# The causal mask of the two-tile score slots: added by VectorE in PSUM instead of by TensorE products

## The edit

In the slots with s = 0 TensorE forms no mask products; the last pass of the scores closes the accumulation and signals. VectorE adds `negm`'s triangle in PSUM to the two diagonal blocks of both heads (128 x 512 elements in all), waits for that, and takes the maximum in two operations: over 128 columns for query tile 0 and over 256 for tile 1. Columns 128 to 255 of tile 0, which before got -1e30, are read by nothing now. The slots with s = 1 and s = 2 keep their two mask products.

```diff
-                            nc.tensor.matmul(ps[:, b0 + a, c0:c0 + n],
-                                             hhi[rows, (p, 4 + p, p)[part], i * P:(i + 1) * P],
-                                             hlo[rows, (br, br, 2 + br)[part], 0:n],
-                                             start=part == 0 and i != 1, stop=False, skip_group_check=True)
+                            mm = nc.tensor.matmul(ps[:, b0 + a, c0:c0 + n],
+                                                  hhi[rows, (p, 4 + p, p)[part], i * P:(i + 1) * P],
+                                                  hlo[rows, (br, br, 2 + br)[part], 0:n],
+                                                  start=part == 0 and i != 1, stop=s == 0 and part == 2, skip_group_check=True)
...
-                for i in tiles_of(s):
-                    c0 = 256 if i == 1 else 0
+                if s:
+                    i = s + 1
                     for a in range(2):
-                        if i == 0:
-                            mm = nc.tensor.matmul(ps[:, b0 + a, 0:256], identb[:], negm[:], start=False, stop=True,
-                                                  skip_group_check=True)
-                        else:
-                            mm = nc.tensor.matmul(ps[:, b0 + a, c0 + i * P:c0 + (i + 1) * P], identb[:], negm[:, 0:P],
-                                                  start=False, stop=True, skip_group_check=True)
+                        mm = nc.tensor.matmul(ps[:, b0 + a, i * P:(i + 1) * P], identb[:], negm[:, 0:P],
+                                              start=False, stop=True, skip_group_check=True)
                 mm.then_inc(S["score"], 1)
...
                 if s == 0:
-                    v, n = ps[:, b0:b0 + 2, :].rearrange("p a (i c) -> p (a i) c", i=2), 4
+                    diag = ps[:, b0:b0 + 2, :].rearrange("p a (q c) -> p a q c", c=P)[:, :, 0:4:3, :]
+                    chain(V.tensor_tensor(diag, diag, negm[:, 0:P].rearrange("p (a q c) -> p a q c", a=1, q=1)
+                                          .broadcast_to([P, 2, 2, P]), ALU.add))
+                    first = att[:, 0, col:col + 4].rearrange("p (a i) -> p a i", i=2)
+                    V.tensor_reduce(first[:, :, 0], ps[:, b0:b0 + 2, 0:P], AX, ALU.max, negate=True)
+                    V.tensor_reduce(first[:, :, 1], ps[:, b0:b0 + 2, 2 * P:4 * P], AX, ALU.max, negate=True).then_inc(S["nmax"], 1)
                 else:
-                    v, n = ps[:, b0:b0 + 2, 0:(s + 2) * P], 2
-                V.tensor_reduce(att[:, 0, col:col + n], v, AX, ALU.max, negate=True).then_inc(S["nmax"], 1)
+                    V.tensor_reduce(att[:, 0, col:col + 2], ps[:, b0:b0 + 2, 0:(s + 2) * P], AX, ALU.max, negate=True
+                                    ).then_inc(S["nmax"], 1)
```

## What the kernel has to compute

```python
smask = (kpos <= tq[:, None])[:, :, None]
p_s = masked_softmax(jnp.einsum("bqgrd,bgqkd->bgrqk", q_r, k_g) * scale, smask)
o_s = jnp.einsum("bgrqk,bgqkd->bqgrd", p_s.astype(v_g.dtype), v_g)
...
wmask = (dist >= 0) & (dist < WINDOW) & (kpos_w >= 0)[None, :]
p_w = masked_softmax(jnp.einsum("bqgrd,bkgd->bgrqk", q_r, kb) * scale, wmask)
o_w = jnp.einsum("bgrqk,bkgd->bqgrd", p_w.astype(vb.dtype), vb)
```

## The kernel as it stood

| | before |
|---|---|
| median of 3 runs | 1335.97 us |
| profiled execution, its time | 1336.82 us |
| its span | 1335.1 us |
| PE (TensorE matmul) busy | 1325.4 us, 99% |
| DVE (VectorE) busy | 743.6 us, 56% |
| ACT (ScalarE) busy | 625.0 us, 47% |
| POOL (GpSimd) busy | 650.0 us, 49% |
| chain that ended last, PE's share | 95% |
| L1093, mask product, 256 columns | x32, median 278 ns |
| L1096, mask product, 128 columns | x96, median 219 ns |
| L2349, maximum | x48, 54.3 us, mean 1131 ns |

### One profiled run, no edit

One profiled execution on the slowest core, in us unless ns is written; L12 is line 12 of the kernel. 1 busy time (PEld: TensorE's weight loads), 2 busy tenths in 40 slices (PEclk: granted clock), 3 DMA queues, 4 the chain that ended last, 5 costly groups with the idle time before them and its releaser, 6 DMA issues.

```text
span 1335.1 us, 22359 instructions
## 1 busy us (share of the span) xinstructions
PE 1325.4 (99%) x8936; PEld 1166.7 (87%) x8936; DVE 743.6 (56%) x1434; ACT 625.0 (47%) x1223; POOL 650.0 (49%) x454
## 2 busy tenths in 40 slices
PE   8999999999999999999999999999999999999999
PEld 6888887778899889998879888887888998899987
DVE  5637777723876137771165387777248751477611
ACT  5563436636555225552335543467356542356511
POOL 4458307644454544554343663176435554354552
PEclk9999999999999999999999999999999999999999
DMA  7316300115333224333222352001233323334322
GB/s 169 127 37 161 96 17 1 33 41 94 95 96 116 98 88 114 108 96 118 87 84 79 75 157 77 1 2 33 64 96 92 98 95 111 95 96 120 103 88 86
DMA packets 176583, 114.91 MB, mean 86 GB/s; under 512 B 48224, under 2 KB 154976, under 8 KB 176480
## 3 DMA queue, kind: packets, MB, share of 16 engines
q1 hardware_dynamic: 174368, 113.22, 30.0%
q10 hardware_dynamic: 2112, 0.26, 0.1%
HBM read 109.80 MB, written 3.67 MB: 85 GB/s over the span
## 4 chain that ended last, share of the span: by engine, by line
PE 95%; DVE 2%; POOL 1%; issue 1%; DMA 1%; ACT 0%; SPq 0%; DVEq 0%
PE ps L796 35%; PE ps L1281 29%; PE ps L846 7%; PE ps L1182 7%; PE ps L1083 2%; PE ps L935 2%; PE ps L1126 2%; PE ps L1109 2%; PE ps L861 1%; PE ps L1135 1%; DMA x_tok<-in_x 1%; PE ps L915 1%; POOL arena L1917 1%; PE ps L1044 1%; PE ps L737 1%
## 5 line engine op out<-in xcount | busy, mean ns | idle before, releaser
L1820 POOL TENSOR_TENSOR w_lo<-w_raw,w_hi 128x2048 fp32r<-128x2048 f32 (+2 forms) x59 | 264.4, 4482 | 313.5 <-ACT w_hi L1386 245.4
L1386 ACT ACTIVATE w_hi<-w_raw 128x2048 fp32r<-128x2048 f32 (+2 forms) x61 | 113.9, 1866 | 232.5 <-PE ps L796 161.3
L1838 POOL TENSOR_TENSOR aT_lo<-ffn_tmp,aT_hi 128x512 fp32r<-128x512 f32 x44 | 63.5, 1443 | 167.4 <-ACT aT_hi L1433 167.4
L2564 DVE SCALAR_TENSOR_TENSOR x_tok<-ps,st,x_tok 128x512 f32<-128x512 f32 x32 | 23.8, 749 | 144.2 <-PE ps L796 144.2
L796 PE MATMUL ps<-w_hi,aT_hi 128*128 128x512 f32 x352 | 95.8, 390 | 0.0
L796 PE MATMUL ps<-w_lo,aT_hi 128*128 128x512 f32 x352 | 95.4, 389 | 0.0
L796 PE MATMUL ps<-w_hi,aT_lo 128*128 128x512 f32 x352 | 95.4, 389 | 0.0
L1394 ACT ACTIVATE w_hi<-w_raw 128x512 fp32r<-128x512 f32 x38 | 24.0, 632 | 131.9 <-PE ps L1281 96.1
L796 PE MATMUL ps<-hT_hi,w_lo 128*128 128x512 f32 x320 | 81.0, 393 | 0.0
L796 PEld LDWEIGHTS ps<-w_lo,aT_hi 128*128 128x128 f32 x352 | 66.1, 188 | 13.8
L796 PEld LDWEIGHTS ps<-w_hi,aT_lo 128*128 128x128 f32 x352 | 66.1, 188 | 13.8
(11 more groups left out here) (383 smaller groups left out, 3342.9 us busy)
## 6 DMA issues: line engine op xcount, KB each, us to landing
w_raw<-in_w_gate_up SPq DMA_DIRECT2D x88, 512.0 KB, 5.1
w_raw<-in_w_in SPq DMA_DIRECT2D x21, 1024.0 KB, 5.4
w_raw<-in_w_down SPq DMA_DIRECT2D x16, 1024.0 KB, 5.1
w_raw<-in_w_down SPq DMA_DIRECT2D x8, 768.0 KB, 4.4
w_raw<-in_w_out SPq DMA_DIRECT2D x16, 256.0 KB, 4.0
w_raw<-in_w_out SPq DMA_DIRECT2D x8, 512.0 KB, 5.0
w_raw<-in_w_in SPq DMA_DIRECT2D x2, 1056.0 KB, 7.2
x_tok<-in_x SPq DMA_DIRECT2D x4, 512.0 KB, 5.5
```

What stands on the lines that cost most here:

```text
L1386: nc.scalar.activation(whi[:, c % 2, 0:kt * w], raw[:, c % 2, 0:kt * w], ACT.Copy).then_inc(S["w_hi"], 1)
L1820: nc.gpsimd.tensor_tensor(wlo[:, c % 2, 0:kt * w], raw[:, c % 2, 0:kt * w], whi[:, c % 2, 0:kt * w].bitcast(F32), ALU.subtract).then_inc(S ...
L1838: nc.gpsimd.tensor_tensor(alo[:, cnt % FT, :], ft[:, cnt % 2, :], ahi[:, cnt % FT, :].bitcast(F32), ALU.subtract).then_inc(S["a_lo"], 1)
```

## A guess before measuring

The prediction took TensorE to set the pace nearly everywhere in the attention slots. Per layer 1.7 us saved less 1.2 paid left 0.5, about 1 us over two layers, taken as 1.8: 1334.2 us, between 1331.2 and 1336.8.

## Timing with the edit

About level: a run takes 0.19% more time than it did.

The kernel with the change takes 1338.8 us (median of 14 runs, 1338.12 to 1339.57), the one before in the same comparison 1336.06 us (median of 14). The ratio is 1.0019, 95% interval 1.0012 to 1.0027: 2.7 us slower, outside the predicted range, where a saving of 1.8 us was forecast; the ratio lies at the edge of the 0.2% within which the prediction put 0.53 of its chances.

The account below looks back on a forecast made before the run.

Parts of the forecast that it names:

- TensorE sets the pace nearly everywhere: Attention slots: TensorE busy 24 of 24 us mid-slots; dropping four mask products saves 0.34 us in each of sixteen slots, at most 5.4.
- VectorE gets 0.6 us more per slot: Slots with s = 0: addition 0.68 us, maxima 0.41 and 0.68, wait 0.05, about 1.8 us where 1.21 stood.
- Slot 3 pays: Slot 3: maximum stands ahead of the subtraction TensorE idles for, so 0.6 us is paid and its own 0.34 hidden.
- Slots 0, 6, 9, 12 and 15 save 0.34 each: These five slots of each layer: exponentials still end before slot k+2 needs them, saving 1.7 us per layer.
- The end of a layer pays 0.6: Slot 18: maximum delays the recurrence's last root, then GpSimd and TensorE's transposes; 0.6 us paid, savings of slots 18, 21 swallowed.
- The sum gives a saving of 1 us: Per layer 1.7 us saved, 1.2 paid, 0.5 left; two layers give about 1 us.
- neither payment need be full: The 0.6 us payments at slot 3 and slot 18 might be partial, so 1.8 us saved was taken.
- The strongest way to the other side: Most slots: late exponentials delay scores two slots on, 0.3 us lost in twelve, about 1338 us; chance of slower 0.16.

## Afterwards

### Why the prediction was wrong

Main cause: the change made VectorE's work in a two-tile slot 0.53 us longer (1.14 to 1.67 us from the start of the maximum to the next operation), and in slots 3 and 6 of each layer work that TensorE waits for stands behind it in VectorE's program order: the recurrence's subtraction in slot 3, in slot 6 the copies that free the PSUM banks of the next transposes. With the change in these two slots alone the kernel took 1338.42 us against 1336.4, 2.0 of the 2.7 us that the whole change lost, while the same change in slots 0, 9, 12 and 15 alone took 1335.5 (within the interval of the times; by the traces 0.6 us a layer saved). Of TensorE's sixteen savings only four, those of slots 0 and 12, reached the end, and the 0.6 us a layer that they bring is lost again behind slots 18 and 21 at the end of the layer.

Point by point:

- *TensorE sets the pace nearly everywhere, and four mask products cost it 0.34 us a slot, at most 5.4 us in all.* The size is right (scores to transposes in slot 15: 1.25 us before, 0.91 after); the reach is wrong, and this is the first step that failed. With the mask left out altogether and VectorE's work 0.2 us a slot shorter than before, 1.9 us were saved, not 5.4; slots 0 and 12 hold 1.2 of it by the traces, and the rest is probably VectorE's. In slot 9 scores and transposes are 1.34 us apart with the products and 1.35 without, as the transposes wait for VectorE's copy of an earlier slot, behind the maximum of slot 8; slot 18 has 1.33 before and after. The products had filled a wait. The argument rested on matmul being busy for 23.95 of 24 us; the weight loads filled 19.41 us of that stretch, and a matmul row can reach over a wait and hide it: six transposes of slot 7 took 1.07 us before with no gap in the row, while their weight loads stood still for 0.26, and 0.83 once the copies that they wait for had been put first. The Trainium skill (Perfetto Trace Analysis, Identifying the Most-Contended Engine) says that matmul busy time is a bad measure of how near a kernel is to the limit, as matmuls are pipelined, and names the weight loads' busy share, with the share of the peak FLOPs, in its place. This trace agrees: 100% by the one, 81% by the other, and the waits that appeared after the change fit the second, though 81% is not itself a count of waits.
- *VectorE gets 0.6 us more per slot.* Right: 0.53 measured, the addition 0.69, the maxima 0.42 and 0.68 with 0.08 overlapping.
- *Slot 3 pays, since the recurrence's subtraction stands behind the maximum.* Right in the way, and nearly in its size: TensorE lost 0.53 us there in each layer.
- *Slots 0, 6, 9, 12 and 15 save 0.34 each, as the exponentials still end in time.* This is the step that turned the sign. Slots 0 and 12 did save (0.29 and 0.30). Slot 9's saving was hidden. Slot 15's 0.30 was given back as 0.29 two slots on, where the scores wait for exponentials that ScalarE begins late behind an activation of 1.05 us; this happens without VectorE's longer work too. Slot 6 saved 0.30 and then lost 0.83 in slot 7: a net loss of 0.53 where a saving of 0.34 stood in the sum. I had checked the way from the maximum to the exponentials and to the scores two slots on, and not the other work that follows the maximum in VectorE's order. The work that counted is the copy that frees the PSUM bank of the next transposes, on ScalarE the same copy behind the exponentials. Putting these two copies first in slot 6, with the change otherwise whole, took 1337.23 us, 1.6 less.
- *The end of a layer pays 0.6, and the savings of slots 18 and 21 are swallowed.* The size is right: 0.6 between the scores of slots 17 and 23, and at most 0.03 in the kernels in which slots 18 and 21 were left as before. The way is right as far as GpSimd, whose first piece after the roots starts 0.50 us later against the scores of slot 18 (258.77 - 252.74 = 6.03; before, 258.29 - 252.76 = 5.53). It then reaches TensorE at two places and not one. Some 0.2 appears at the transposes that wait for GpSimd's pieces. More, 0.33, comes one slot earlier, where the transposes of slot 18's probabilities wait 0.56 for GpSimd's scaling, which stands behind the first three pieces in GpSimd's order.
- *The sum gives a saving of 1 us, but as neither payment need be full, 1.8.* Both were nearly full, 0.53 and 0.6 a layer where 0.6 each was put; no row stood behind the 0.8 us more. It was the savings that fell short: 1.7 a layer in the sum, and 0.06 measured (0.59 in slots 0 and 12, less 0.53 lost at slot 6).
- *The strongest way to the other side: the exponentials come late in most slots, 1338 us.* The time was near, but for another reason: at most 0.08 us a layer, at the scores of slot 20, can be put down to late exponentials behind VectorE's work, and the loss sits in few slots.

The ledger of a layer, from the starts of the scores in the traces before and after: -0.29 (slot 0), +0.53 (slot 3), -0.30 and +0.83 (slot 6), 0 (slot 9), -0.30 (slot 12), -0.29 and +0.29 (slot 15), +0.6 (slots 18 to 22), about +1.1. Two layers make 2.2 of the measured 2.7 us.

### What to carry to other kernels

Before you take work from a busy engine, look at each place where it is done for what that engine does next, and when the data of that next step were ready: work that fills a wait is worth nothing, and a busy matmul row need not show the wait, as in slots 7 and 9 here. When you lengthen an operation on an engine with idle time, follow everything that stands behind it in that engine's program order, not only its own result; copies that free a buffer for the bound engine are easily missed. Where such a copy is ready early, putting it first can cost nothing, as in slot 6 here.

### What the runs showed of the hardware

Splitting the maximum was cheaper than the lengths of its operations suggest. One behind the other on VectorE in the kernel after, two maxima over 256 and 512 elements of PSUM took 0.94 us from the first start to the start of the next operation (205.16 to 206.10), a single one over 768 elements 0.87 (207.84 to 208.71 in the kernel before): 0.07 us for one instruction more. The addition, which the maxima must wait for, cost 0.73 (204.43 to 205.16) and no overlap. The Trainium skill (Perfetto Trace Analysis, Optimizing Scalar/DVE Operations) gives about 125 ns of access overhead per VectorE operation on PSUM in engine time, and about twice that in the profiled length. Here the profiled lengths of 0.424 and 0.680 us (medians) for 256 and 512 elements leave about 0.17 us that does not grow with the elements, and 0.07 of it shows between neighbours; both are smaller than the figures of the Trainium skill, and the measurement decides.
